# First stage of an encoder trunk: the first tile's norm and turn ahead of the weight splits, with a second landing place for weights

### What is the reference?

```python
def rms_norm(x, g):
    y = x * lax.rsqrt(jnp.mean(x * x, axis=-1, keepdims=True) + NORM_EPS)
    return y * g

def hybrid_layer(x, p, g_mix, w_in, ...):
    h = rms_norm(x, g_mix)          # x: 1024 + 256 tokens, D_MODEL 1024
    proj = h @ w_in                 # columns: q, k, v, gated-linear-attention inputs, gates
    aq, ak, av, lq, lk, lv, lr, laf, lab, gate_a, gate_l = jnp.split(proj, offs, axis=-1)
    ...                             # attention and gated linear attention, merged, added to x
    x = x + expert_choice_ffn(rms_norm(x, g_moe), ...)
    x = x + jax.nn.sigmoid(rms_norm(x, g_ple) @ w_ple_gate) * (p @ w_ple_proj)
    return x                        # then a last rms_norm
```

### Which lines change?

The order of the work at the start is now: norm of tile 0, split of block 0, turn of tile 0, norm of tile 1, split of block 1, and then the loop as before without its first turn. Block 1 lands in memory that a later stage uses for `q_t`, so that in this stage a load waits for the split two blocks earlier; the later stage goes back to one place. The squares, of which only the sum is used, are written where the normalised rows will stand, and wait for the turn that last read them there.

```diff
--- before.py
+++ after.py
@@ -214,30 +214,33 @@
 class WeightRing:
 
 
-    def __init__(self, core, first, mem):
+    def __init__(self, core, first, second, mem):
         sb = lambda name: mem.enter_context(core.nc.sbuf_tensor(name, [P, KT, WB], F32R))
-        self.raw = core.raw
+        self.raw = [core.raw, second]
         self.hi, self.lo = zip(first, (sb("w_hi1"), sb("w_lo1")))
         self.blocks = core.io["w_blk"]
         self.loaded, self.high_done, self.low_done, self.used = (core.kept_sems("w_" + x, 2) for x in "loaded high low used".split())
 
     def load(self, eng, block):
         n, b, use = block
-        eng.wait_ge(self.low_done[1 - b], use + b)
+        if self.raw[0] is self.raw[1]:
+            eng.wait_ge(self.low_done[1 - b], use + b)
+        else:
+            eng.wait_ge(self.low_done[b], use)
         n = n if isinstance(n, int) else ds(n, 1)
         src = self.blocks[n:n + 1] if isinstance(n, int) else self.blocks[n]
-        eng.dma_start(self.raw[:, :, :], src.rearrange("o p k c -> (o p) k c")).then_inc(self.loaded[b], 16)
+        eng.dma_start(self.raw[b][:, :, :], src.rearrange("o p k c -> (o p) k c")).then_inc(self.loaded[b], 16)
 
     def high(self, act, block):
         _, b, use = block
         act.wait_ge(self.loaded[b], use * 16 + 16)
         act.wait_ge(self.used[b], use)
-        act.activation(self.hi[b][:, :, :], self.raw[:, :, :], ACT.Copy).then_inc(self.high_done[b], 1)
+        act.activation(self.hi[b][:, :, :], self.raw[b][:, :, :], ACT.Copy).then_inc(self.high_done[b], 1)
 
     def low(self, eng, block):
         _, b, use = block
         eng.wait_ge(self.high_done[b], use + 1)
-        eng.tensor_tensor(self.lo[b][:, :, :], self.raw[:, :, :], self.hi[b][:, :, :].bitcast(F32),
+        eng.tensor_tensor(self.lo[b][:, :, :], self.raw[b][:, :, :], self.hi[b][:, :, :].bitcast(F32),
                           ALU.subtract).then_inc(self.low_done[b], 1)
 
     def ready(self, pe, block):
@@ -325,7 +328,6 @@
         sb = lambda name, shape, dt=F32: mem.enter_context(nc.sbuf_tensor(name, shape, dt))
         g = sb("n_gain", [P, D])
         x = sb("n_x", [P, 2, D])
-        sq = sb("n_sq", [P, 2, D])
         xn = sb("n_xn", [P, 2, D])
         st = sb("n_stat", [P, 2, 4])
         SLOTS = 5
@@ -355,12 +357,13 @@
 
         def walk(split, norm, turn, product):
             products = iter(range(len(order)))
-            for n in range(FIRST):
-                split(nth(n))
             norm(0)
+            split(nth(0))
+            turn(0)
             norm(1)
+            split(nth(1))
             for t in range(NT + 1):
-                if t < NT:
+                if 0 < t < NT:
                     turn(t)
                 if t + 2 < NT:
                     norm(t + 2)
@@ -403,7 +406,9 @@
             def norm(t):
                 b, use = t % 2, t // 2
                 act.wait_ge(x_in[b], use * 16 + 16)
-                act.activation(sq[:, b, :], x[:, b, :], ACT.Square, accum_out=st[:, b, 0:1]).then_inc(sq_done[b], 1)
+                if t >= 2:
+                    act.wait_ge(tr_done, t - 1)
+                act.activation(xn[:, b, :], x[:, b, :], ACT.Square, accum_out=st[:, b, 0:1]).then_inc(sq_done[b], 1)
                 act.wait_ge(ms_done[b], use + 1)
                 act.activation(st[:, b, 2:3], st[:, b, 1:2], ACT.Sqrt).then_inc(rt_done[b], 1)
 
@@ -2425,9 +2430,11 @@
                 k2 = head_mem.enter_context(nc.sbuf_tensor("k_high", [P, KV_HEADS, T], F32R))
                 va = head_mem.enter_context(nc.sbuf_tensor("v_ones", [P, NT, 3 * HD], F32))
                 with ExitStack() as ring_mem:
-                    ring = WeightRing(core, gate_pair, ring_mem)
+                    second = qt[:, :, :].rearrange("p h t -> p (h t)")[:, 0:KT * WB].rearrange("p (k c) -> p k c", c=WB)
+                    ring = WeightRing(core, gate_pair, second, ring_mem)
                     tiles = GateTiles(core, ring, gate_out)
                     stage_norm_and_token_major(core, ah, al, ring, x_ahead)
+                    ring.raw = [core.raw, core.raw]
                     stage_rope(core, ah, al, ring, qt, k1, k2, va, x_ahead)
                 stage_attention(core, ah, al, tiles, qt, k1, k2, va)
                 core.release_old()
```

### Where does the old version spend its time?

How to read it: one execution, slowest core, us unless ns; L and a number is a source line. 1 busy time by engine, 2 the same in 40 slices (tenths; PEclk the granted TensorE clock), 3 DMA queues, 4 the chain that set the end, 5 groups by cost and what they waited for, 6 DMA issues and landing times. The chain is left out here.

```text
span 2384.9 us, 33937 instructions
## 1 busy us (share of the span) xinstructions
PE 2177.9 (91%) x14162; PEld 1923.8 (81%) x14162; DVE 909.8 (38%) x1730; ACT 666.9 (28%) x1198; POOL 179.8 (8%) x258
## 2 busy tenths in 40 slices
PE   5995997999999999689995799999999999999998
PEld 5995873555677778578884799999999999999586
DVE  4202653444277596544657111111111111111365
ACT  3311213555243443444331111111111111111465
POOL 0112110000000000010000000001100000000000
PEclk9997997999999999899997899999999999999999
DMA  3212310111312322643222777777776777677221
GB/s 133 107 65 86 111 68 22 23 23 23 116 52 98 99 71 71 205 148 113 101 88 109 267 260 252 261 246 251 252 251 237 256 261 250 232 252 241 57 84 67
DMA packets 195827, 352.22 MB, mean 148 GB/s; under 512 B 21440, under 2 KB 72768, under 8 KB 194272
## 3 DMA queue, kind: packets, MB, share of 16 engines
q1 hardware_dynamic: 177296, 286.24, 35.2%
q0 software_dynamic: 18384, 63.84, 8.2%
HBM read 295.57 MB, written 54.44 MB: 147 GB/s over the span
## 5 line engine op out<-in xcount | busy, mean ns | idle before, releaser
L2076 PE MATMUL ps<-e_x,e_raw 128*128 128x160 f32 x4096 | 561.0, 300 | 0.0
L2076 PEld LDWEIGHTS ps<-e_x,e_raw 128*128 128x128 f32 x4096 | 558.7, 191 | 0.4
L2076 PE MATMUL ps<-e_h,e_raw 128*128 128x160 f32 x2048 | 296.7, 299 | 0.0
L2076 PEld LDWEIGHTS ps<-e_h,e_raw 128*128 128x128 f32 x2048 | 281.6, 190 | 0.9
L2181 ACT ACTIVATE aff_hidden<-ps 128x160 f32<-128x160 f32 x128 | 38.8, 303 | 495.7 <-PE ps L2076 495.7
L2201 DVE TENSOR_TENSOR aff_hidden<-ps,aff_hidden 128x160 f32<-128x160 f32 x128 | 41.5, 324 | 288.7 <-ACT aff_hidden L2181 288.7
L158 PE MATMUL ps<-act_hi,w_hi 128*128 128x512 f32 (+1 forms) x384 | 144.6, 377 | 6.1 <-DVE w_lo L308 4.3
L868 PE MATMUL ps<-a_p,v_ones 128*128 128x512 f32 (+1 forms) x288 | 140.3, 569 | 0.0
L159 PE MATMUL ps<-act_lo,w_hi 128*128 128x512 f32 (+1 forms) x384 | 138.8, 362 | 0.0
L160 PE MATMUL ps<-act_hi,w_lo 128*128 128x512 f32 (+1 forms) x384 | 138.5, 361 | 0.0
L2209 DVE TENSOR_SCALAR e_y_s<-ps,gate_s 128x256 f32<-128x256 f32 x64 | 30.9, 483 | 272.5 <-PE ps L2126 272.5
(11 more groups left out here) (294 smaller groups left out, 3731.1 us busy)
## 6 DMA issues: line engine op xcount, KB each, us to landing
e_raw<-in_w_gate_e SPq DMA_DIRECT2D x32, 2048.0 KB, 7.9
e_raw<-in_w_up_e SPq DMA_DIRECT2D x32, 2048.0 KB, 11.8
e_raw<-in_w_down_e SPq DMA_DIRECT2D x32, 2048.0 KB, 8.3
w_raw<-in_w_blk SPq DMA_DIRECT2D x10, 1024.0 KB, 4.9
w_raw<-fm_scratch SPq DMA_DIRECT2D x80, 128.0 KB, 2.4
w_raw<-in_w_blk SPq DMA_DIRECT2D x16, 512.0 KB, 5.2
fm_scratch<-gate_out POOLq DMA_DIRECT2D x32, 256.0 KB, 2.3
tm_scratch<-m_x POOLq DMA_DIRECT2D x50, 128.0 KB, 2.0
```

The lines of the kernel that those rows point to most:

```text
L2076: last = pe.matmul(ps[:, bank, 0:CAP], raw[slot][:, k, cols], src[:, k, :], start=(k == 0), stop=(k == KT - 1))
```

### How long did it take before?

| what | us |
|---|---|
| time, median of 3 runs (2385.85 to 2388.51) | 2385.9 |
| span of the profiled execution | 2384.9 |
| PE busy in the span | 2177.9 (91%) |
| DVE, ACT, POOL busy | 909.8, 666.9, 179.8 |
| transfers issued at the start: first tile, identity, gain, block 0, second tile | 1.02, 1.47, 1.93, 2.40, 2.88 |
| issue of block 1 | 13.78 |

### What was predicted before the run?

Inputs bound TensorE at the start; from the first product TensorE sets the pace. The VectorE chain to 17.7 us plus a 1.94 us turn starts that product 11.6 us earlier, at about 19.7; forecast 2374.5 us, range 2371 to 2379.

### Faster or slower?

Faster: a run takes 0.51% less time than it did.

| | before | changed |
|---|---|---|
| time, median of 4 runs each (us) | 2385.88 | 2373.66 |
| lowest and highest (us) | 2384.15, 2388.51 | 2368.95, 2377.73 |
| ratio, with its 95% interval | | 0.9949 [0.9933, 0.9966] |
| span of the profiled execution (us) | 2384.9 | 2375.9 |
| PE busy (us, share of the span) | 2177.9 (91%) | 2179.1 (92%) |

The kernel is 12.2 us faster. TensorE does the same work; the first of the 40 slices, in which it waited, is the one that filled up.

A forecast was written before the change was run, and what follows sets the result against it.

The forecast's parts named there:

- the first product: Start of the kernel on TensorE: forecast to start at about 19.7 instead of 31.33 us, 11.6 us earlier.
- The chain: VectorE at the start: high half ends at 11.4 us, then low half, turn's low half and second norm, to 17.7 us.
- the first normalised tile: First norm at the start: tile normalised at about 9.7 us, after the gain row and a scaling of 1.28 us.
- the row of gains for the first norm: Load at the start: issued at 1.93 us, takes 5.0 us, so there at about 7 us, last input of the first norm.
- the weights for the chain on VectorE: Load at the start: first weights land at 9.5 us, just as the first tile is normalised.
- the second turn: TensorE ahead of the first product: takes 1.94 us after the second norm, done at 17.7 us.
- all later stages only shift: Everything behind the start: products and turns run as before, and later stages shift, being chained through engines of this core.
- The wait of 4.6 us at the third block: TensorE's products up to 200 us: the one wait there, 4.6 us, which the change leaves alone.
- The squares' new place: ScalarE's squares: their new wait on the turn before costs nothing, since ScalarE has already waited for that turn.
- the second landing place: Second block's load: goes out right behind the second tile and should land near 13 us; no separate gain was given.
- block 1 is not urgent: Second weight block at the start: its low half is done near 20 us, before the second product wants it.
- the named danger: TensorE clock: one more 60 us slice falls from nine to seven tenths, costing about 13 us, 2387 us; within 0.2% had 0.07.

### Why was the prediction right?

**The main cause.** TensorE's first product waited for the turns (transpositions on TensorE) of two normalised tiles, and those stood behind two weight splits, the second of which waited for a load, in the lists of ScalarE and VectorE. With the norm and the turn of the first tile ahead of them the first product starts at 19.59 us, where it had started at 31.33: 11.7 us earlier. The whole kernel became 12.2 us faster, 2385.88 to 2373.66 us. The new order alone, with the old single landing place, took 2375.76 us against 2385.78 of the kernel before in the same batch (ratio 0.9953, interval 0.9939 to 0.9968), as much as the whole change (0.9949, interval 0.9933 to 0.9966): the order is the gain. Runs with the same mean granted clock, 0.961, agree: spans of 2380.5 us before (median of 5 runs), 2368.0 with the order alone (1) and 2367.9 with the whole change (2).

**The chain was read rightly.** The prediction followed VectorE's list and named 9.7 us for the first normalised tile, 17.7 for the second and 19.7 for the first product; the trace has 10.1, 17.9 and 19.6. It could be this close because almost every term was a duration of the same instruction on the same shape in the trace before, and because the start of each link was taken from the landing of its last input: the row of gains for the first norm (forecast 7 us, and 7.43 in the trace) and the weights for the chain on VectorE (9.5, and 9.96).

Some of the closeness is luck. The weights landed 0.44 us later than forecast, and the second turn was counted with its full 1.94 us, while the first product began 1.62 us after that turn's start; the two misses partly cancel. And the time itself, 2374.5 us forecast and 2373.66 measured, scatters by more than that difference: ten later runs of the changed kernel had a median of 2376.08 us, 9.7 us faster than the kernel before beside them.

Before the change ScalarE stood idle for 7.16 us ahead of the first weights, at 9.52 us, because the squares stood later in its list; in the changed kernel it squares the first tile at 4.66 us. The Trainium skill, "Trainium Architecture — The Big Picture", section "Inside one NeuronCore", says that each engine has its own instruction stream and that the engines synchronise only through semaphores. The traces agree with that: an input that had landed was not used until the engine's own list came to it.

**What is still there.** In the changed kernel TensorE still waits 16.0 us for its two turns. The first product's own inputs, the low halves of block 0 and of the first tile, were written at 14.19 and 15.33 us, but the second turn stands ahead of it in TensorE's list and starts at 17.97. Whether a first product ahead of the second turn would gain more was not tested.

**The lead was carried.** The prediction held that all later stages only shift. Between the first traces of the two kernels the lead was 12.0 us when the third weight block began and 12.2 us at the 5,201st of 14,162 matmuls; between the second ones it was 13.4 and 14.0 us. So it was carried, within what two executions of one kernel differ by (2.3 us at that matmul in the kernel before). The wait of 4.6 us at the third block stayed. The squares' new place cost nothing that can be seen: ScalarE shows no wait on a turn ahead of them.

**What was told without its weight: the second landing place.** The prediction listed it beside the order and gave it no share. It did say that block 1 is not urgent: its low half would be done near 20 us (20.1 in the trace), before the second product wants it, and that one began at 23.65 us. With the new order and the old landing place that low half came at 23.15 us and the second product began at 24.04, so it was still in time, and the third turn waited about 0.1 us for its input. With the old order and the second landing place alone the first product started at 26.0 us and the kernel took 2379.01 us (ratio 0.9975, interval 0.9962 to 0.9987), since there the first norm stood behind the second split. So either part shortens the same wait; their gains don't add: the first product starts at 19.52 us with the order alone and at 19.59 with both.

**The clock, the named danger, took a little.** The prediction feared one slice more at the lower clock, 13 us. In both traces of the changed kernel the granted clock is 0.91 in two stretches of 20 us of a later stage, the merge, near 1040 and 1070 us, where the kernel before has 1.00 in both of its traces; the lead fell there by 3.1 us in either, from 11.86 to 8.78 us in the first. Over 10 runs the mean granted clock of the changed kernel was 0.9588, over 22 of the kernel before 0.9597; single runs of the two scatter from 0.957 to 0.962, so that a lasting loss is neither shown nor excluded. Compared at one clock, 0.961, the median spans are 2380.5 us before (5 runs) and 2367.9 us changed (2 runs), 12.6 us apart. Why the clock fell in just those stretches stays open: nothing was run that isolates it, and the two traces with one part of the change alone, one each, don't have them.

The start itself shows both levels of the clock: in the changed kernel a matmul of 256 columns follows every 0.21 us from the start of the first product, which is 1.2 GHz, and from 22.1 us on every 0.12 us. The Trainium skill, "TensorE: Matmul & The Clock Gate", section "What's actually happening", says that the clock has two states, 1.2 and 2.4 GHz, and that the default is the lower one until activity releases it. The trace agrees: the slower step comes first, behind an engine that had mostly waited.

### What carries over to other kernels?

When the busiest engine waits at the start, write down for each engine the order of its own list and ask which entry its first result really needs; an input that has landed helps nobody while its consumer waits for another one higher in the list. Two remedies for one wait (work that goes ahead, a load that goes out earlier) are not two gains: cost each with the other in place, and look at the slack that is left. And compare two traces by the same instruction along the whole kernel: a lead that shrinks later has a place where it shrinks.

### What was not expected of the hardware?

The scatter of this single-core kernel goes with the clock: 22 runs of the same kernel spread from 2377.55 to 2389.78 us, and at a mean granted clock of 0.961 the median span was 2380.5 us (5 runs), at 0.959 it was 2385.3 us (8 runs). A difference of 5 us between two traces says nothing until the clocks are compared.

The PEclk column has a blind spot. In the stretch of the first product it reads 1.00 though the matmuls step at half rate, as the lines of the changed kernel show:

```profile
20.16 0.41 PE L160 MATMUL ps<-w_hi,act_lo 128*128 128x256 f32 x1
...
20.38 0.41 PE L158 MATMUL ps<-w_hi,act_hi 128*128 128x256 f32 x1
...
22.21 0.28 PE L158 MATMUL ps<-w_hi,act_hi 128*128 128x256 f32 x1
...
22.33 0.28 PE L159 MATMUL ps<-w_lo,act_hi 128*128 128x256 f32 x1
```

and their stretch (start and end, length, then by engine busy time and instructions, PEclk, DMA share, GB/s):

```profile
19.50:21.90 2.40, 2.40 (x14) 2.40 (x13) 1.96 (x8) 1.58 (x3) 0.00 (x0) 1.00 0.49 191
```

Steps of 0.21 us become steps of 0.12 us, and the column stays at 1.00. From 90.6 us on the same instructions step by 0.21 us again, and there the column does fall, to 0.83 from 90 to 100 us. The trace's record of the clock begins only at 22.1 us, where the step changes, and what lies before it counts as 1.00. At the beginning of a trace the rate of the matmuls is to be trusted, not the column.
